# The last mixer's attention: one over the row sum applied inside the transposing product

**Trace summary.** How to read it: one execution, slowest core, us unless ns; L and a number is a source line. 1 busy time by engine, 2 the same in 40 slices (tenths; PEclk the granted TensorE clock), 3 DMA queues, 4 the chain that set the end, 5 groups by cost and what they waited for, 6 DMA issues and landing times.

```text
span 1830.3 us, 21154 instructions
## 1 busy us (share of the span) xinstructions
PE 1771.3 (97%) x8117; PEld 1407.6 (77%) x8117; DVE 1034.8 (57%) x1255; ACT 706.1 (39%) x1089; POOL 174.2 (10%) x128
## 2 busy tenths in 40 slices
PE   7999799999999999999999999989998899999997
PEld 6886588888888878778888888756557678888886
DVE  6998564433444555654424444569846676627753
ACT  5655542212233344332212224464554444314431
POOL 0010010000000100110000004572200200000001
PEclk9999899999999999999999999999999899999998
DMA  5110322322332311132322232423201222312221
GB/s 180 70 47 27 98 92 92 112 106 73 111 115 81 123 69 52 64 115 92 126 69 92 92 127 81 144 75 110 87 26 68 69 83 109 118 69 92 100 95 46
DMA packets 28051, 164.61 MB, mean 90 GB/s; under 512 B 4511, under 2 KB 5675, under 8 KB 11596
## 3 DMA queue, kind: packets, MB, share of 16 engines
q1 hardware_dynamic: 25088, 158.11, 24.6%
q10 hardware_dynamic: 2892, 5.55, 1.0%
HBM read 156.28 MB, written 4.47 MB: 88 GB/s over the span
## 4 chain that ended last, share of the span: by engine, by line
PE 89%; DVE 7%; ACT 2%; issue 1%; POOL 1%; DMA 0%; DVEq 0%; SPq 0%; ACTq 0%; POOLq 0%
PE PS L619 27%; PE PS L620 26%; PE PS L621 26%; PE PS L724 1%; PE PS L725 1%; PE PS L726 1%; DVE W_lo L1778 1%; DVE X L2382 1%; DVE R L1763 1%; DVE SSUM L2246 1%; DVE H_lo L1758 1%; DVE WK L2212 1%; PE PS L766 1%; PE PS L1007 1%; POOL ISC L1722 0%
## 5 line engine op out<-in xcount | busy, mean ns | idle before, releaser
L619 PE MATMUL PS<-H_hi,W_hi 128*128 128x512 f32 x1600 | 641.0, 401 | 23.6 <-DVE H_lo L1758 17.1
L621 PE MATMUL PS<-H_hi,W_lo 128*128 128x512 f32 x1600 | 626.2, 391 | 0.0
L620 PE MATMUL PS<-H_lo,W_hi 128*128 128x512 f32 x1600 | 626.0, 391 | 0.0
L1114 ACT ACTIVATE W_hi<-W_raw 128x2048 fp32r<-128x2048 f32 (+2 forms) x130 | 262.7, 2020 | 682.1 <-PE PS L621 682.1
L619 PEld LDWEIGHTS PS<-H_hi,W_hi 128*128 128x128 f32 x1600 | 302.0, 189 | 104.8 <-issue 37.2
L1778 DVE TENSOR_TENSOR W_lo<-W_raw,W_hi 128x2048 fp32r<-128x2048 f32 (+2 forms) x130 | 331.0, 2546 | 49.0 <-ACT W_hi L1114 48.7
L621 PEld LDWEIGHTS PS<-H_hi,W_lo 128*128 128x128 f32 x1600 | 301.8, 189 | 64.6
L620 PEld LDWEIGHTS PS<-H_lo,W_hi 128*128 128x128 f32 x1600 | 302.5, 189 | 59.7 <-issue 1.4
L619 PE MATMUL PS<-HID_hi,W_hi 128*128 128x512 f32 x640 | 250.8, 392 | 9.9 <-DVE HID_lo L1909 9.8
L620 PE MATMUL PS<-HID_lo,W_hi 128*128 128x512 f32 x640 | 250.2, 391 | 0.0
L621 PE MATMUL PS<-HID_hi,W_lo 128*128 128x512 f32 x640 | 250.0, 391 | 0.0
(11 more groups left out here) (284 smaller groups left out, 1525.4 us busy)
## 6 DMA issues: line engine op xcount, KB each, us to landing
W_raw<-in_inp SPq DMA_DIRECT2D x13, 1024.0 KB, 4.8
W_raw<-in_pw SPq DMA_DIRECT2D x11, 1024.0 KB, 4.8
W_raw<-in_gu0a SPq DMA_DIRECT2D x11, 1024.0 KB, 4.8
W_raw<-in_gu0b SPq DMA_DIRECT2D x11, 1024.0 KB, 4.8
W_raw<-in_gu1a SPq DMA_DIRECT2D x11, 1024.0 KB, 4.8
W_raw<-in_gu1b SPq DMA_DIRECT2D x11, 1024.0 KB, 4.8
W_raw<-in_gu2a SPq DMA_DIRECT2D x11, 1024.0 KB, 4.8
W_raw<-in_gu2b SPq DMA_DIRECT2D x11, 1024.0 KB, 4.8
```

Of the source, the lines that this page charges most:

```text
L619: nc.tensor.matmul(dst[:], wh, x_hi[:, k, :], start=(k == first), stop=False)
L620: nc.tensor.matmul(dst[:], wh, x_lo[:, k, :], start=False, stop=False)
L621: return nc.tensor.matmul(dst[:], wl, x_hi[:, k, :], start=False, stop=(k == last))
L1114: nc.scalar.activation(W_hi[b][:, 0:n], W_raw[b][:, 0:n], ACT.Copy).then_inc(w_hi, 1)
```

**Timings so far.**

- median of 3 runs: 1835.86 us (1831.41 to 1837.56)
- the profiled execution: 1832.11 us, its span 1830.3 us
- TensorE busy: 1771.3 us, 8117 matmul records
- VectorE busy: 1034.8 us
- ScalarE busy: 706.1 us
- mean granted TensorE clock: 0.986

**Computes.**

```python
rel = jax.nn.relu(jnp.einsum('bthe,bse->bths', qib, ki))
iscore = jnp.einsum('bths,bth->bts', rel, wib)
_, sel = lax.top_k(iscore, k_sel)            # 128 keys per query
...
logits = jnp.einsum('bthd,btkd->bhtk', qb, k_g) * d ** -0.5
logits = jnp.where(valid[:, None], logits, -1e30)
p = jax.nn.softmax(logits, axis=-1)
return jnp.einsum('bhtk,btkd->bthd', p, v_g)
```

**Change tried.** Instead of scaling E2 in place, ScalarE writes a diagonal matrix per head: the identity times RDEN per row, 128x128, in `DI`. The transposes of E2 by the identity become plain matmuls with E2's block as weights and that diagonal as the moving operand: out[key, query] = sum over rows of E2[row, key] DI[row, query], which is the transposed block with each query's column scaled. `DI` has two tiles, by the parity of the job, each for both heads, in the tails of two weight buffers.

```diff
+        DI = [sb(f"DI{i}", [P, 2, P], at=w_at + 11264 * i + 10240) for i in range(2)]
...
             for c in range(b + 1):
-                last = nc.tensor.transpose(TO_BANK[:, c * P:(c + 1) * P], E2[:, i, c * P:(c + 1) * P], ident)
+                last = nc.tensor.matmul(TO_BANK[:, c * P:(c + 1) * P], E2[:, i, c * P:(c + 1) * P], DI[n % 2][:, i, :],
+                                        start=True, stop=True)
             last.then_inc(a_pt_ps, 1)
...
         def dsa_scaled(n):
 
-            w = P * (DSA_JOBS[n][0] + 1)
             act.wait_ge(a_rec, n + 1)
             for i in range(2):
-                nc.scalar.activation(E2[:, i, 0:w], E2[:, i, 0:w], ACT.Copy, scale=RDEN[:, n % 2, i:i + 1]).then_inc(a_p, 1)
+                nc.scalar.activation(DI[n % 2][:, i, :], ident, ACT.Copy, scale=RDEN[:, n % 2, i:i + 1]).then_inc(a_p, 1)
```

**Outcome.** Run time stayed within half a per cent, up by 0.34%.

The median is now 1839.83 us (15 runs, 1838.64 to 1844.06) against 1835.12 us before (15 runs, 1831.41 to 1837.56). The ratio is 1.0034 with a 95% interval of 1.0027 to 1.0042: 5.0 to 7.7 us slower, 6.2 in the middle. In the profiled pair the span went from 1830.3 to 1838.2 us, +7.9. The forecast was +7.7, the upper end of that interval, and 1843 us, 3.2 above the median. The direction and the cost per product came out as worked out. The share that waits would hide was set too low, and in the profiled pair a longer stretch at half clock, which kernels without the new products have too, made up for it.

A forecast was written before the change was run, and what follows sets the result against it. The prediction took TensorE, busy 97% of the span, to bound the kernel. 9.1 us for products less 0.4 for ScalarE less 1.0 hidden gave +7.7; on the shown median 1835.9 that is 1843.6, taken as 1843 us, range 1838 to 1850.

The forecast's parts named there:

- The cost of TensorE's half: Last mixer's sparse attention: 80 transposes become plain fp32 products, 0.112 us more each, +9.1 us in all.
- Edges: Rival: the 32 new product groups also pay 0.35 us each at their edges, 11.2 us on top, 1855; chance 0.06.
- A ratio of four: Rival: a transpose group holds TensorE's array a quarter of the product's 0.223 us, difference 0.167, +12.0, 1848; chance 0.05.
- The hidden part: Before 1304 us in the sparse attention: VectorE's unbroken runs hide 1.0 us of what TensorE adds.
- what PE waits for there moves with PE: Behind 1302.99 us VectorE itself waits for a bank copy PE has just filled, so TensorE's waits there hide nothing.
- ScalarE: 32 scalings become 128-wide diagonals, 5.2 us less busy; only 0.4 us credited, where transposes wait for the scaling.
- VectorE hides everything before 1304 us: Rival: VectorE sets the pace of the first two stretches and hides all 3.7 us there: +5.0, 1841; chance 0.13.
- Faster: Rival: all 5.2 us of ScalarE come through at the transposes, products cost TensorE nothing: 1830.7 us; chance 0.04.
- The sum: Whole kernel: 9.1 on TensorE less 0.4 for ScalarE less 1.0 hidden gives +7.7 us.

The follow-up runs named there:

- e1_plain: Kernel before with its 80 transposes made plain fp32 products by the identity, ScalarE's in-place scaling kept: 1840.69 us, ratio 1.0032 to before.
- e5_fp32r: Changed kernel with E2 and the diagonals in fp32r format, so a product is one record: 1834.61 us, ratio 0.9994 to before.
- e4_last4: Kernel before with the change only in jobs 12 to 15, 32 of the 80 products: 1839.0 us, ratio 1.0023 to before.
- e4b_third4: Kernel before with the change only in jobs 8 to 11, 24 of the 80 products: 1834.95 us, ratio 1.0000 to before.
- e7_old_norec: Kernel before with VectorE's four 128x512 reciprocals in the retention's norm replaced by copies: 1825.15 us, ratio 0.9946 to before.
- e8_new_norec: Changed kernel with VectorE's four 128x512 reciprocals in the retention's norm replaced by copies: 1835.86 us, ratio 1.0004 to before.
- e2_diag: Changed kernel with the transposes by the identity put back, the diagonals written but not read: 1833.11 us, ratio 0.9990 to before.
- e3_twice: Changed kernel with each product issued twice, the second over the first: 1855.3 us, ratio 1.0116 to before.
- e9_root: Kernel before with ScalarE's reciprocal root in the retention's norm in place of square root and VectorE's reciprocal: 1826.81 us, ratio 0.9963 to before.

**Why the prediction was right, and what was wrong in it.**

- **The cost of TensorE's half: right.** 0.112 us a product was predicted from L684 and L974; the groups give 0.115 on average, and e1_plain and e5_fp32r tie it to the second record.
- **Edges: none, right.** A group of one costs 0.22 us, four cost 0.90. The rival that would have added 11 us falls.
- **A ratio of four: falls.** A transpose, and an fp32r product, hold TensorE for half of the plain product's time.
- **The hidden part: the step that failed.** 1.0 us was credited to VectorE's runs and 0.4 to ScalarE, 1.4 together; it was 2.5. The gaps of TensorE, from the last product matmul ahead, shrank from 0.92 to 0.68 us at 1239 us, from 0.30 to nothing at 1253, from 1.31 to 0.37 at 1302, from 1.87 to 1.26 at 1304.7 and from 1.24 to 0.73 at 1369: 0.24 + 0.30 + 0.94 + 0.61 + 0.51 = 2.6. The first three are what I had named, at slightly less (0.22, 0.22 and 0.89 with ScalarE's share). The last two I had put at nothing with the words "what PE waits for there moves with PE". Only VectorE's gap at 1302.99 had been looked at, and its releaser was read as TensorE's matter, not ScalarE's queue; the same run in front of 1369 us, with the same reciprocal, was not looked up. e4_last4 and e4b_third4 show both places, e7_old_norec and e8_new_norec what the cover is made of.
- **ScalarE: about half of what it gives.** 0.4 was credited. Between the marks it gives 0.8 beside the products (e1_plain against the kernel after) and about 0.7 beside transposes (e2_diag without its half-clock stretch), 0.5 of it up to 1304.7 us in both, because the shorter second scaling lets the bank's copy behind it start sooner. What was left out is this path over the copy and VectorE, as only transposes that wait for the scaling had been counted. The 2.5 us above hold ScalarE's share too.
- **VectorE hides everything before 1304 us: falls**, as 6.4 stays where 5.0 was its price. The ratio's interval, 5.0 to 7.7, only touches that price; e3_twice, with 15.3 where this rival gave 10.5, decides. But it was nearer than my chance of 0.13 made it look: jobs 8 to 11 cost 1.2 of their 2.7 us, and up to 1304.7 us the whole change costs 1.57 (1307.04 - 1230.03 = 77.01 against 75.44), where its 31 products there add some 3.6.
- **Faster: falls** by 160 records and 0.112 us.
- **The sum.** +7.7 was predicted and the profiled pair has +7.9, but by other terms: 0.44 for the first two products, 6.40 between the marks, and 1.16 of half clock behind the first wait, less 0.8 that the trace was ahead by, and 0.7 in the stages behind. The longer half-clock stretch doesn't come from the new products: e2_diag, e4_last4 and e7_old_norec, which add nothing ahead of slot 95, take 1.16 to 1.20 us more there than the kernel before, while e1_plain, with the same two products as the change, takes 1.01 in all, and e3_twice, which adds most, 0.61. So that the sum met the profiled pair within 0.2 us was luck. Over many runs the middle is +6.2, near 0.44 + 6.40 = 6.8, which leaves the longer stretch out. The price for a product and the waits, not the match of 7.7 and 7.9, are what the experiments bear out.

**What to carry to other kernels.**

To fold a scale into a transpose by a diagonal turns each fp32 transpose into a plain fp32 product, at twice the TensorE time; where TensorE is the bound it has to be paid for by waits for the scaling, and here only 0.8 us of ScalarE's 5.2 came through. If the operands may be fp32r, the fold costs nothing that could be measured. Before a wait is written off as moving with the bottleneck, follow it back in the chain to the last long instruction of another engine: two of VectorE's four 3.35 us reciprocals (at 1297 and 1364 us) made a run in which work on TensorE was free, and taking all four out was worth 6.8 us, where the change could win 5.2 on ScalarE at most.

**What the runs showed of the hardware.**

- A plain fp32 product of 128 columns is two records of 0.111 us, a transpose and an fp32r product are one of 0.111 and 0.113 us, with full 128x128 weights and nothing at the edges of a group.
- A reciprocal of 128x512 on VectorE takes 3.35 us, 4.9 times the 0.69 of a multiplication of that shape. ScalarE's reciprocal root took 0.69 us on the same shape, the time of its square root; it needed four table loads of 1.28 us, as the square root did. e9_root measures 6.8 us between the two ways in this kernel. The Trainium skill (ScalarE: Activation LUTs, What it computes) advises VectorE's reciprocal with ScalarE's square root in place of `Rsqrt`; the function used here is another one.
- Behind the same wait of 4.9 us the granted clock came back from 0.50 to 1.00 sooner in some traces than in others, worth about 1.2 us between two executions. Stretches of 3.4 us at half clock stood behind the short waits at 1302 to 1304 us in two traces (e2_diag, e5_fp32r) and not in those of the kernels before and after, and behind the wait ahead of the output projection in e8_new_norec and not in e7_old_norec, whose wait is as long. What decides it stays open, also whether the stretches of e2_diag and e5_fp32r come with their edits; it wasn't tried.
